# Two-layer diffusion trunk on one core: the modulation blocks of both mixers share one ring slot, and two of them move into routing

## The edit

- Layer 0: blocks 11 to 15 are all loaded into slot 2 (before: slots 1, 0, 2, 1, 0). The two blocks of the output projection `wout 0` come ahead of block 11 in the order of loads, in slots 1 and 0, instead of behind block 15.
- Layer 1: blocks 16 to 21 are all loaded into slot 0 and computed behind groups 0 to 5 (before: slots 0, 0, 1, 0, 1, 0 behind groups 0, 2, 4, 5, 6, 7). The output projection `wout 1` comes behind block 21, in slots 2 and 1.
- Blocks 22 and 23 leave the attention of layer 1: TensorE and VectorE compute them in routing, ahead of the matmuls "pos" (L1130) and "slot" (L1139). Block 23 is loaded after block 22 is used, just ahead of pair 2 of the experts.
- GpSimd writes and spreads the gate of blocks 22 and 23 between its first gathers of layer 1 instead of ahead of them.
- The second half of `uq` is released one group of heads later.

```diff
--- before.py
+++ after.py
@@ -59,15 +59,14 @@
 def turned_before(n):
 
     m = n - (1 if n < MOD_FIRST else 2)
-    return m if m >= (0 if n < MOD_FIRST else MOD_FIRST) and n not in (16, 17) and not is_gate(m) else None
+    return m if m >= (0 if n < MOD_FIRST else MOD_FIRST) and n not in (16, 17, 22, 23) and not is_gate(m) else None
 
 
 WIN_ORDER = (3, 4, 2, 0, 1, 5, 6)
 TURNED_BY_SCALAR = (1, 2)
 MOD_LATE = 12
 MOD_AFTER = ({0: ((), (11,)), 1: ((), (12,)), 2: ((), (13,)), 3: ((), (14,)), 4: ((), (15,)), 5: ((14, 15), ())},
-             {0: ((), (16,)), 2: ((), (17,)), 4: ((), (18,)), 5: ((), (19,)), 6: ((), (20,)), 7: ((), (21,)),
-              8: ((), (22,)), 9: ((), (23,))})
+             {0: ((), (16,)), 1: ((), (17,)), 2: ((), (18,)), 3: ((), (19,)), 4: ((), (20,)), 5: ((), (21,)), 7: ((20, 21), ())})
 LEVELS_AFTER_GROUP = {2: (0, 1), 4: (2,), 5: (3,), 6: (4,), 8: (5,), 9: (6,), 10: (DIAG,)}
 
 
@@ -218,7 +217,11 @@
         to_features("h2T", layer, 2)
         add(("router", layer, 2), "v")
         back(layer, 2)
+        if layer == 1:
+            modulation(22)
         add(("pos", layer), "v")
+        if layer == 1:
+            modulation(23)
         add(("slot", layer), "v")
     return jobs
 
@@ -488,33 +491,36 @@
         for n in range(MOD_FIRST):
             mod_block(n, (2, 0, 1, 2)[n])
         win = rows(I["even_w_in"][0], DC)
+        wout = [rows(I[name][0], DC) for name in ("even_w_out", "mla_w_o")]
         nwin = len(WIN_ORDER)
 
         def big_block(n):
 
-            lo, hi = WIN[WIN_ORDER[n]]
-            add_block(("win", WIN_ORDER[n]), win[:, :, lo:hi], (DC, hi - lo), n % 2)
+            if n < nwin:
+                lo, hi = WIN[WIN_ORDER[n]]
+                add_block(("win", WIN_ORDER[n]), win[:, :, lo:hi], (DC, hi - lo), n % 2)
+            else:
+                k = n - nwin
+                add_block(("wout", 0, k), wout[0][:, :, k * 512:k * 512 + 512], (DC, 512), n % 2)
 
         big_block(0)
         big_block(1)
         for n in range(nwin):
             mod_block(mod_behind(n))
-            if n + 2 < nwin:
-                big_block(n + 2)
+            big_block(n + 2)
         for m in range(mod_behind(nwin), 16):
-            mod_block(m, (1, 0, 2, 1, 0)[m - mod_behind(nwin)])
-        for n in range(2):
-            add_block(("wout", 0, n), rows(I["even_w_out"][0], DC)[:, :, n * 512:n * 512 + 512], (DC, 512), 2 - n)
+            mod_block(m)
         add_block(("dkv",), rows(I["mla_w_dkv"][0], DC), (DC, KVR + RD), 0)
         add_block(("dq",), rows(I["mla_w_dq"][0], DC), (DC, QR), 1)
         add_block(("ukv",), rows(I["mla_w_ukv"][0], 2), (2, 2048), 2)
         for n in range(2):
             add_block(("uq", n), rows(I["mla_w_uq"][0], 3)[:, :, n * 768:n * 768 + 768], (3, 768), n)
-        for m in range(16, MODS):
-            if m == 22:
-                add_block(("wout", 1, 0), rows(I["mla_w_o"][0], DC)[:, :, 0:512], (DC, 512), 2)
-            mod_block(m, (0, 0, 1, 0, 1, 0, 1, 0)[m - 16])
-        add_block(("wout", 1, 1), rows(I["mla_w_o"][0], DC)[:, :, 512:1024], (DC, 512), 1)
+        for m in range(16, 22):
+            mod_block(m, 0)
+        for n in range(2):
+            add_block(("wout", 1, n), wout[1][:, :, n * 512:n * 512 + 512], (DC, 512), 2 - n)
+        for m in range(22, MODS):
+            mod_block(m, 0)
         blockno = {key: n for n, (key, _, _) in enumerate(blocks)}
         first1 = blockno[("dkv",)]
 
@@ -627,6 +633,8 @@
                 if layer:
                     sp.wait_ge(y_cleared, 32)
                 for i in range(PAIRS):
+                    if i == SETS - 1 and layer == 1:
+                        load(blockno[("mod", 23)])
                     if i == SETS - 1:
                         for s in range(RING):
                             sp.wait_ge(slot_used[s], slot_of[:first1 if layer == 0 else len(blocks)].count(s))
@@ -667,7 +675,7 @@
             for n in range(first1, first1 + RING):
                 load(n)
             every_expert(0)
-            for n in range(first1 + RING, len(blocks)):
+            for n in range(first1 + RING, blockno[("mod", 23)]):
                 load(n)
             pairs(1)
             results_back(1)
@@ -735,7 +743,12 @@
                                             bounds_check=2 * TOK - 1, oob_is_err=False).then_inc(y_out, 16)
 
                 gather(0)
+                if layer == 1:
+                    gate_rows(22)
+                    gate_rows(23)
                 gather(1)
+                if layer == 1:
+                    spread_gate(1, 1)
                 for i in range(PAIRS):
                     if i + 2 < PAIRS:
                         gather(i + 2)
@@ -794,9 +807,6 @@
             gate_rows(17)
             pool.wait_ge(placed, NT)
             spread_gate(1, 0)
-            gate_rows(22)
-            gate_rows(23)
-            spread_gate(1, 1)
 
             pairs(1)
             dma(normw, I["final_norm_w"].unsqueeze(0).to_broadcast([P, D]), final_in)
@@ -972,10 +982,9 @@
                         .then_inc(bank_filled, 1)
                     if g == 0:
                         used(("qT1", g, 1), ("uq", 0))
-                    if g == 2:
-                        used(("qT1", g, 1), ("uq", 1))
                     if g == 3:
-                        used(("qT1", g, 3), ("ukv",))
+                        for block in (("ukv",), ("uq", 1)):
+                            used(("qT1", g, 3), block)
 
                 def scores(n):
                     g, t = groups[n]
```

## The program it belongs to

```python
for l in range(DEPTH):
    mc = jnp.split(jax.nn.silu(c_ctx) @ mod_w[l] + mod_b[l], 6, axis=-1)
    ms = [m[:, None, :] for m in jnp.split(jax.nn.silu(c) @ mod_w[l] + mod_b[l], 6, axis=-1)]
    hc = adaln_input(ctx, norm1_w[l], mc[0], mc[1])
    hs = adaln_input(lat, norm1_w[l], ms[0], ms[1])
    ...
    ctx = ctx + mc[2] * oc
    lat = lat + ms[2] * os_
    hc = adaln_input(ctx, norm2_w[l], mc[3], mc[4])
    hs = adaln_input(lat, norm2_w[l], ms[3], ms[4])
    ctx = ctx + mc[5] * hier_moe(hc, ...)
    lat = lat + ms[5] * hier_moe(hs, ...)
```

## Baseline

| what | value |
|---|---|
| time, median of 3 runs | 1131.79 us (1131.79 to 1131.97) |
| profiled execution, its time / its span | 1131.79 us / 1129.9 us |
| TensorE busy, of the span | 953.8 us, 84% |
| attention of layer 0 (241 to 278 us): TensorE busy / DMA share | 35.12 of 37 us / 0.81 |
| attention of layer 1 (700 to 760 us): TensorE busy / DMA share | 57.17 of 60 us / 0.52 |
| attention of layer 1, end (760 to 794 us): TensorE busy / DMA share | 27.99 of 34 us / 0.83 |
| routing of layer 1: TensorE idle ahead of L1130 / of L1139 | 7.1 us / 6.0 us |
| pair 2 of layer 1: load issued | 836.4 us |
| pairs of layer 1 (885 to 1085 us): TensorE busy / DMA share | 176.77 of 200 us / 1.01 |

### Profiler output for the unedited kernel

One profiled execution on the slowest core, in us unless ns is written; L12 is line 12 of the kernel. 1 busy time (PEld: TensorE's weight loads), 2 busy tenths in 40 slices (PEclk: granted clock), 3 DMA queues, 4 the chain that ended last, 5 costly groups with the idle time before them and its releaser, 6 DMA issues.

```text
span 1129.9 us, 15188 instructions
## 1 busy us (share of the span) xinstructions
PE 953.8 (84%) x6262; PEld 499.8 (44%) x6262; DVE 437.4 (39%) x943; ACT 241.5 (21%) x525; POOL 108.6 (10%) x131
## 2 busy tenths in 40 slices
PE   4799979889893899978896989998993999988785
PEld 3455554467453333323243645666453333333332
DVE  0436474676335223222137225535134232222235
ACT  2145333243021110000013024434030100100011
POOL 0400000010000111111100200001000111111100
PEclk9899989989996899989998999999995899998998
DMA  9845461496745699999996251558953799999992
GB/s 352 268 149 191 178 234 61 166 316 244 318 195 212 226 423 424 424 425 426 424 404 244 53 205 58 199 178 301 389 226 154 262 424 424 425 425 426 424 394 85
DMA packets 84744, 320.83 MB, mean 284 GB/s; under 512 B 10155, under 2 KB 13755, under 8 KB 60864
## 3 DMA queue, kind: packets, MB, share of 16 engines
q1 hardware_dynamic: 69200, 288.86, 64.2%
q0 software_dynamic: 13696, 26.14, 6.8%
q10 hardware_dynamic: 1776, 4.81, 1.1%
HBM read 312.95 MB, written 26.53 MB: 300 GB/s over the span
## 4 chain that ended last, share of the span: by engine, by line
PE 60%; DMA 19%; DVE 10%; SPq 5%; ACT 4%; issue 2%; DVEq 0%; ACTq 0%; POOLq 0%; PEldq 0%
PE bank L824 28%; DMA ARENA<-in_moe_w_up 16%; PE bank L1166 12%; PE bank L1196 5%; SPq L620 3%; PE bank L864 3%; DMA ARENA<-in_mod_w 3%; PE bank L1153 2%; PE bank L1063 1%; SPq L623 1%; PE bank L1176 1%; PE bank L1035 1%; PE bank L1002 1%; DVE X L1991 1%; PE bank L1217 1%
## 5 line engine op out<-in xcount | busy, mean ns | idle before, releaser
L1166 PE MATMUL bank<-ARENA 128*64 128x512 f32 x960 | 229.0, 633 | 35.3 <-DMA ARENA<-in_moe_w_up 33.7
L824 PE MATMUL bank<-ARENA,hT 128*128 128x512 f32 (+3 forms) x480 | 190.9, 557 | 6.9 <-DVEq L2072 3.7
L1166 PEld LDWEIGHTS bank<-ARENA 128*64 128x64 f32 x960 | 76.4, 146 | 184.2 <-issue 181.8
L824 PEld LDWEIGHTS bank<-ARENA,hT 128*128 128x128 f32 x480 | 92.8, 196 | 97.7 <-issue 85.0
L1196 PE MATMUL bank<-ARENA 128*64 128x512 f32 x512 | 116.9, 598 | 15.1 <-ACT ARENA L1502 15.1
L1939 DVE TENSOR_TENSOR ARENA<-bank,ARENA 128x256 f32<-128x256 f32 x32 | 13.6, 425 | 241.8 <-ACT ARENA L1492 233.1
L1492 ACT ACTIVATE ARENA<-bank 128x256 f32<-128x256 f32 x32 | 12.3, 384 | 370.8 <-PE bank L1166 349.1
L728 POOL DMA_INDIRECT ARENA<-h_dram,ARENA x32 | 36.9, 1153 | 410.6 <-PE bank L1153 212.0
L1954 DVE SCALAR_TENSOR_TENSOR GATE<-bank,ARENA,GATE 128x512 f32<-128x512 f32 x60 | 42.3, 746 | 84.5 <-PE bank L1196 84.5
L864 PE MATMUL bank<-ARENA,cond 128*32 128x128 f32 x1536 | 53.4, 298 | 19.7 <-DMA ARENA<-in_mod_w 18.8
L824 PE MATMUL bank<-hT,ARENA 128*128 128x384 f32 x192 | 64.9, 500 | 6.0 <-DVE hT L2100 5.3
(11 more groups left out here) (314 smaller groups left out, 988.5 us busy)
## 6 DMA issues: line engine op xcount, KB each, us to landing
ARENA<-in_moe_w_down SPq DMA_DIRECT2D x32, 2048.0 KB, 31.1
ARENA<-in_moe_w_gate SPq DMA_DIRECT2D x30, 2048.0 KB, 26.7
ARENA<-in_moe_w_up SPq DMA_DIRECT2D x30, 2048.0 KB, 31.4
ARENA<-in_mod_w SPq DMA_DIRECT2D x24, 2048.0 KB, 10.3
ARENA<-in_even_w_in SPq DMA_DIRECT2D x6, 2048.0 KB, 8.8
y_dram<-ARENA POOLq DMA_DIRECT2D x2, 3072.0 KB, 15.4
ARENA<-y_dram SPq DMA_DIRECT2D x6, 1024.0 KB, 16.1
GATE<-mod_dram POOLq DMA_DIRECT2D x8, 512.0 KB, 5.4
```

Source lines behind the costliest of these rows:

```text
L824: last = nc.tensor.matmul(out, lhs(c), rhs(c), start=(c == 0), stop=(c == chunks - 1))
L1166: last = nc.tensor.matmul(banks[2 + i % 2][64 * e:64 * e + 64, :], XGT[:, c, 64 * e:64 * e + 64], w[:, e, :, c, :], start=(c == 0), stop=( ...
```

## On the chip

Run time went up by 3.6%.

The changed kernel takes 1172.41 us (median of 4 runs, 1167.86 to 1176.76), the kernel before 1131.79 us: a ratio of 1.0364, 95% interval 1.0322 to 1.0407. That is 40.6 us more, where 22 were forecast, and above the range. The profiled execution took 1175.2 us, its span is 1173.3 us.

What follows compares the result with a forecast made beforehand. TensorE was taken to set the pace of two mixer stages, so its gains or waits there move to the end. Layer 0 13 + 3, layer 1 net 5, routing 1: 22 us more, 1153.5 us, range 1142 to 1162.

Steps and rivals of the forecast that it cites:

- The main cause: Attention of both layers: lost lookahead, a block's load starts only after the block before is used up, 9.0 us per gap.
- The lengths of the waits: Attention: plus 13.0 us over four gaps in layer 0; waits of 4.4 and 8.3 us in layer 1.
- the clock behind the waits: Attention: slow matmuls after half the waits, plus 3 us in layer 0; 1.5 for the clock in layer 1.
- what leaving out work is worth: Attention of layer 1: a wait of 2.9 us, its slow matmuls (1.5) and two blocks of about 2.3 us removed, minus 9.
- the late load of pair 2: Routing of layer 1: expert pair 2 is loaded 30 us later, beside the first gather, an estimated plus 1 us.
- The other forecast for routing: Routing of layer 1: block 23, loaded after block 22, is ready about when its matmuls fit into idle time.

## Looking back

### Why the prediction was too low

**The main cause was named rightly.** The change gave up lookahead: blocks that had been loaded up to three ahead now share one slot, so a load of 2 MB (8.8 us alone on the queues) starts only when the block before it is used up, and where TensorE has only 3.9 to 8.0 us of other work between two blocks, it waits. With the three slots given back to layer 0 alone the kernel took 1151.6 us instead of 1172.4, with the old slots and places given back to layer 1 alone 1151.2 us. The two gains, 20.8 and 21.3 us, are together 42.1 us and cover the 40.6 us that the change cost. The remaining part of the change, the two gate blocks computed in routing, made no difference when it was made alone (ratio 0.9986, 0.9965 to 1.0007).

The forecast of 22 us was 18.6 us too low. Four parts make up 18.3 of them, worked out below from the traces: 7.6 us of slow clock, 4.9 us at the end of layer 1's attention, 4.1 us behind the late load of expert pair 2, and 1.7 us of waits. (Also, 22 us on 1131.8 are 1153.8 and not 1153.5, which changes nothing.)

**The lengths of the waits were sized well.** Layer 0: 13.0 us forecast, 14.1 in the trace (3.86, 2.31, 4.10, 3.80). Layer 1: 4.4 + 8.3 = 12.7 forecast, 13.3 in the trace (4.12, 4.98, 4.17). Working with the time from the end of one user of a slot to the start of the next, against the load's own time, was enough for that.

**The step that failed first: the clock behind the waits.** The prediction let half of the waits slow the matmuls, 3 us in layer 0 and 1.5 in layer 1. In fact six of the seven blocks that waited ran slow: 3.64, 3.27 and 3.64 us in layer 0, 2.58, 3.64 and 3.64 us in layer 1, where 1.95 is the full speed (2.4 GHz, granted clock 1.00); over a block of 3.64 us the granted clock was 0.50, the lower level (1.2 GHz). Only the shortest wait, 2.31 us, left the speed alone. But the length of a wait does not settle it: with the old slots of layer 1 put back and layer 0 as in the changed kernel, a wait of 2.29 us in layer 0 was followed by a block of 3.60 us, and in the changed kernel the wait of 4.12 us by one of only 2.58. The matmuls right behind were often slow as well (up to 2.34 us instead of 1.50). Over the seven blocks that is 4.7 + 4.0 us, and 1.6 + 1.8 us behind them: 12.1 us where 4.5 were put down, 7.6 more. In layer 0 this closes the sum: 14.1 + 4.7 + 1.6 = 20.4 against the measured 20.3. The granted clock over the stretch was 0.84, and 0.99 once the slots were given back. The Trainium skill, "TensorE: Matmul & The Clock Gate", section "HAM oscillation — how this bites in real kernels", describes such a loop: each round of matmuls waits for a DMA and each starts at the reduced clock. This trace agrees, six times out of seven.

**The step that failed second: what leaving out work is worth.** The prediction booked 9 us for layer 1: a wait of 2.9 us with slow matmuls (1.5 us), and the two gate blocks at 2.3 us each. All that did go away. But the blocks had stood in the last groups of the attention, where the softmax chain on ScalarE and VectorE is slower than TensorE's own work; they had filled its waits. Without them TensorE waited 3.2 us for ScalarE, and the next two groups ran at half speed (2.83 and 2.82 us instead of about 1.5): 5.8 us, of which a wait of 0.9 us had been there before, so 4.9 us were given back. The wait came with the old slots, too (2.1 us), and was down to 0.87 us when the blocks were put back, so it hangs on their absence; the ring only made it longer. Layer 1 then reads 13.3 + 4.0 + 1.8 + 4.9 - 9.0 = 15.0 against the measured 15.4, where plus 5 was forecast.

**The step that failed third: the late load of pair 2.** One microsecond was set down for the first gather of layer 1, which had to share the queues with the 6 MB of expert pair 2, now loaded just ahead of it. It took 8.6 instead of 3.4 us, and pair 0 started that much later: 5.2 us. The load of pair 3 waits for the buffers of pair 0 and came 5.1 us later with it. From that load on the expert stage runs at the pace of the queues, before as after (246.7 and 246.8 us to the end, DMA share 1.01 and 1.00 over 204 us), and nothing is made up. With pair 2 held until the gather had landed, the gather took 3.4 us again, and even so the end did not move (1172.0 us). The load of pair 3 was issued 7.0 us earlier in the stage, but pair 2's, now later still, was ahead of it in the queues, which from then on were full without a break (share 1.01). Pair 2 also ran beside the next small transfer, the gate rows that GpSimd reads back: they took 12.8 instead of 5.1 us to land, and TensorE waited 7.9 us behind them, but under full queues that wait was taken up again. In the kernel before, pair 2's load had been issued 34.7 us ahead of the gather and was over by then. The cost is that of loading it late, on either side of the gather. The Trainium skill, "DMA: Bandwidth & Descriptors", section "Issuing engines are not separate DMA queues", states that transfers issued by different engines run on the same 16 DMA engines and interleave. The trace agrees: the gather is GpSimd's and pair 2 is SyncE's, and it is the one that is slow when the other is under way. The windows over the gather, of the changed kernel and of the one before (DMA share and GB/s last):

```profile
908.00:918.00 10.00, 0.67 (x3) 0.67 (x4) 0.00 (x0) 0.00 (x0) 3.33 (x5) 0.52 1.02 425
```

```profile
871.00:875.00 4.00, 0.49 (x2) 0.49 (x3) 0.00 (x0) 0.00 (x0) 1.05 (x1) 0.50 0.20 52
```

**What held besides.** The other forecast for routing, that blocks 22 and 23 fit into TensorE's idle time, held: the gather was issued 37.7 us later than before, when the mixer was already 38.2 us behind. The last 3 us of the profiled execution's span lie in the experts of layer 0 and the start of layer 1. In the traces of four variants made from the changed kernel this stretch is within 1 us of before, so the 3 us are the spread of single executions (1167.9 to 1176.8 us) and not the change.

**One thing stays open.** When the gate blocks alone were put back into the attention of the changed kernel, the time did not move (1171.7 us): the gather was fast again, but block 22, loaded behind 4 MB of projection weights, came 4.0 us late. A version in which block 23 uses another slot, so that pair 2 can be loaded earlier, was not tried; whether the move into routing can pay remains unanswered.

### What to carry to other kernels

Before a ring is narrowed, write down for each slot the work between the end of one user and the start of the next, and compare it with the time of a load from issue to landing; each shortfall is a wait of the bound engine, and here the waits cost nearly half as much again in clock (12.1 us on 27.4). A block of work taken off the busiest engine is worth its length only where that engine is the pace; in a stretch that another chain paces it was filling, and it leaves a wait behind. And a bulk load that is moved to just ahead of a stage which the queues bound costs its time there. Here it more than doubled the time of each small transfer that it met, and moving it off the first one put it onto the next and left the end where it was.

### What the runs showed of the hardware

- TensorE's granted clock fell behind short stops: after waits of 3.8 to 5.0 us within an otherwise dense stretch the 64 small matmuls of a block took 2.6 to 3.6 us instead of 1.95. Behind waits of 2.3 us both happened: 1.95 us after 2.31 in the changed kernel, 3.60 us after 2.29 with layer 1's old slots put back.
- A gather of GpSimd, 3.4 us from issue to use on quiet queues (DMA share 0.20), took 8.6 to 8.9 us when a load of 6 MB had been issued 4 to 5 us ahead of it. The two transfers of 512 KB that read the gate rows back took 12.8 instead of 5.1 us to land beside such a load.
- With the queues full (share 1.01 over 220 us) this one core's loads and stores moved 417 GB/s.
